# Who copies the turned rows in the expert stage

## What was changed

ScalarE copies both banks of turned rows, high then low, and counts both on one semaphore; VectorE copies neither. TensorE waits for two counts per block.

```diff
@@ scalar
-            def rows_hi(j):
+            def rows(j):
                 act.wait_ge(x_full, j + 1)
-                act.activation(xT[0][:, :, :], x_ps[0][:, :].rearrange("p (k t) -> p k t", k=DC), ACT.Copy).then_inc(x_hi, 1)
+                for a in range(2):
+                    act.activation(xT[a][:, :, :], x_ps[a][:, :].rearrange("p (k t) -> p k t", k=DC), ACT.Copy).then_inc(x_copied, 1)
...
                 act.activation(act_g[:, :], gu_ps[:, 0:HALF_FF], ACT.Silu, scale=1 / WS).then_inc(act_ready, 1)
-                rows_hi(j + 1)
+                rows(j + 1)
                 for n, part in early:
                     split(n, part)
@@ vector
-            def rows_lo(j):
-                dve.wait_ge(x_full, j + 1)
-                dve.tensor_copy(xT[1][:, :, :], x_ps[1][:, :].rearrange("p (k t) -> p k t", k=DC)).then_inc(x_lo, 1)
-
...
                 dve.scalar_tensor_tensor(out=hid[:, :], in0=gu_ps[:, HALF_FF:FF], scalar=1 / WS, in1=act_g[:, :],
                                          op0=ALU.mult, op1=ALU.mult).then_inc(hid_ready, 1)
-                rows_lo(j + 1)
                 for n, part in early:
                     split(n, part)
@@ tensor
-                pe.wait_ge(x_hi, j + 1)
-                pe.wait_ge(x_lo, j + 1)
+                pe.wait_ge(x_copied, 2 * j + 2)
```

More of the change, by code:

```diff
@@ L1834, in experts @@
         x_full = sem("x_full")
-        x_hi = sem("x_hi")
-        x_lo = sem("x_lo")
+        x_copied = sem("x_copied")
         ident_ready = sem("ident_ready")
@@ L1995, in _ @@
             act.preload_act_table(ACT.Silu)
-            def rows_hi(j):
+            def rows(j):
                 act.wait_ge(x_full, j + 1)
-                act.activation(xT[0][:, :, :], x_ps[0][:, :].rearrange("p (k t) -> p k t", k=DC), ACT.Copy).then_inc(x_hi, 1)
+                for a in range(2):
+                    act.activation(xT[a][:, :, :], x_ps[a][:, :].rearrange("p (k t) -> p k t", k=DC), ACT.Copy).then_inc(x_copied, 1)
             def first():
-                rows_hi(0)
+                rows(0)
                 for part in range(2):
@@ L2047, in first @@
             def first():
-                rows_lo(0)
                 for part in range(2):
```

## The computation

```python
MOE_EXPERTS = 32; MOE_TOPK = 2; MOE_FF = 512; D_MODEL = 1024

def expert_block(args):
    xe, e = args
    return (jax.nn.silu(xe @ w_gate[e]) * (xe @ w_up[e])) @ w_down[e]

yb = lax.map(expert_block, (xb, blk_e)).reshape(cap, D)
return jnp.zeros_like(h).at[buf_tok].add(yb * buf_gate[:, None].astype(h.dtype))
```

## Baseline

| what | before |
|---|---|
| median of 3 runs | 2796.16 us |
| lowest and highest | 2793.77 and 2796.41 us |
| the profiled execution, own time | 2789.14 us |
| its span | 2787.4 us |
| TensorE (PE) busy | 2478.0 us, 89% |
| VectorE (DVE) busy | 1590.0 us, 57% |
| ScalarE (ACT) busy | 1467.1 us, 53% |
| GpSimd (POOL) busy | 1117.5 us, 40% |

### Its profile

One profiled execution on the slowest core, in us unless ns is written; L12 is line 12 of the kernel. 1 busy time (PEld: TensorE's weight loads), 2 busy tenths in 40 slices (PEclk: granted clock), 3 DMA queues, 4 the chain that ended last, 5 costly groups with the idle time before them and its releaser, 6 DMA issues. The chain is left out here.

```text
span 2787.4 us, 60855 instructions
## 1 busy us (share of the span) xinstructions
PE 2478.0 (89%) x20997; PEld 1505.2 (54%) x20998; DVE 1590.0 (57%) x2751; ACT 1467.1 (53%) x2197; POOL 1117.5 (40%) x737
## 2 busy tenths in 40 slices
PE   6889869999999999999999969993899999999991
PEld 2455436666666666666666635552445555455451
DVE  3566635454544545454444435655787777876773
ACT  3566536565564656555655612332666555655653
POOL 0000025455454536454554500012475555555551
PEclk9999989999999999999999979995999999999996
DMA  7222128677685858676775863334999899997967
GB/s 255 91 91 91 45 65 157 115 153 143 123 160 109 157 110 159 120 149 116 138 148 107 161 195 134 121 115 161 342 325 342 261 291 305 319 322 227 318 199 267
DMA packets 767094, 502.17 MB, mean 180 GB/s; under 512 B 622482, under 2 KB 640570, under 8 KB 766992
## 3 DMA queue, kind: packets, MB, share of 16 engines
q1 hardware_dynamic: 742544, 458.17, 60.6%
q0 software_dynamic: 24496, 43.30, 6.9%
HBM read 303.82 MB, written 56.74 MB: 129 GB/s over the span
## 5 line engine op out<-in xcount | busy, mean ns | idle before, releaser
L859 POOL TENSOR_TENSOR attend_split<-attend_prob,attend_split 128x1024 f16<-128x1024 f32 (+1 forms) x256 | 601.6, 2371 | 572.7 <-ACT attend_split L909 572.7
L902 ACT ACTIVATE attend_prob<-attend_s_ps,attend_neg_max 128x1024 f32<-128x1024 f32 (+1 forms) x384 | 342.8, 896 | 418.4 <-DVE attend_neg_max L987 418.4
L981 DVE TENSOR_REDUCE attend_mx<-attend_s_ps 128x1 f32<-128x512 f32 (+1 forms) x640 | 395.1, 636 | 194.6 <-PE attend_s_ps L1088 179.8
L98 PE MATMUL attend_o_ps<-attend_v,attend_pT 128*128 128x128 f16 x2304 | 394.1, 220 | 7.7 <-DMA attend_pT<-attend_split 7.1
L100 PE MATMUL attend_o_ps<-attend_v,attend_pT 128*128 128x128 f16 x2304 | 394.2, 220 | 0.0
L99 PE MATMUL attend_o_ps<-attend_v,attend_pT 128*128 128x128 f16 x2304 | 394.1, 220 | 0.0
L909 ACT ACTIVATE attend_split<-attend_prob 128x1024 f16<-128x1024 f32 (+1 forms) x256 | 297.2, 1161 | 4.1
L2106 PE MATMUL experts_gu_ps<-gate_up_hi,experts_xThi 128*64 128x512 f16 x1280 | 256.3, 387 | 46.3 <-DVE gate_up_lo L1792 33.6
L2106 PE MATMUL experts_gu_ps<-gate_up_lo,experts_xThi 128*64 128x512 f16 x1280 | 255.2, 385 | 0.0
L2106 PE MATMUL experts_gu_ps<-gate_up_hi,experts_xTlo 128*64 128x512 f16 x1280 | 254.8, 384 | 0.0
L1940 POOL DMA_INDIRECT x<-experts_y_out,experts_target x80 | 194.8, 2435 | 139.5 <-DVE experts_y_out L2044 110.2
(11 more groups left out here) (285 smaller groups left out, 4941.2 us busy)
## 6 DMA issues: line engine op xcount, KB each, us to landing
shared<-in_w_up SPq DMA_DIRECT2D x64, 1024.0 KB, 7.8
down_raw<-in_w_down SPq DMA_DIRECT2D x64, 1024.0 KB, 9.4
shared<-in_w_gate SPq DMA_DIRECT2D x32, 1024.0 KB, 6.5
gate_raw<-in_w_gate SPq DMA_DIRECT2D x32, 1024.0 KB, 6.4
shared<-in_mod_w SPq DMA_DIRECT2D x8, 2048.0 KB, 8.1
project_x_t<-in_xc SPq DMA_DIRECT2D x9, 1024.0 KB, 8.5
attn<-attend_o_out SPq DMA_DIRECT2D x128, 64.0 KB, 1.6
gate_up_hi<-attn SPq DMA_DIRECT2D x16, 512.0 KB, 3.9
```

Of the source, the lines that this page charges most:

```text
L98: pe.matmul(out, lhs[0], rhs[0], start=first, stop=False)
L859: pool.tensor_tensor(split[part][par][:, 1, :], prob[:, cols[part][0]:cols[part][1]], split[part][par][:, 0, :], ALU.subtract).then_inc(lo ...
L902: act.activation(prob[:, k0:k1], row[:, k0:k1], ACT.Exp, bias=neg_max[:, 1:2], scale=SOFTMAX_SCALE, accum_out=rsum[:, n:n + 1]).then_inc(s ...
L981: step.did(dve.tensor_reduce(mx[:, c:c + 1], s_ps[:, c, 0:SB[c][1]], AX.X, ALU.max))
```

## On the chip

New time over old: 1.0045, so close to no change.

| what | before | after |
|---|---|---|
| median | 2796.16 us (5 runs, 2792.02 to 2796.41) | 2807.17 us (5 runs, 2803.61 to 2808.66) |
| ratio | | 1.0045, 95% interval [1.0035, 1.0056] |
| span of the profiled execution | 2787.4 us | 2805.5 us |
| first to last expert block (start of its gate and up products, 79 steps) | 765.67 us | 777.24 us |

The kernel is slower by 0.45%, some 12.6 us (0.0045 times 2796.16; the interval gives 9.8 to 15.7 us); the two medians are 11.0 us apart. The last row is the one to compare: the expert stage alone grew by 11.57 us. The rest of the 18.1 us between the two spans is ahead of the stage: the first expert block began at 1954.13 us before and at 1960.83 us after.

What follows compares the result with a forecast made beforehand. TensorE sets the pace, held at changes of expert by the last weight split, which hangs on ScalarE. Adding 8.0 us there and perhaps 0.3 us at the start, removing nothing, it predicted 2803.5 us, between 2798.5 and 2808.5.

Steps and rivals of the forecast that it cites:

- the last split of the weights hangs on ScalarE: Change of expert: VectorE's low half waits for ScalarE's high half, idling 0.32 us; TensorE waits 16 times, 31.5 us together.
- its 0.68 us was worth nothing: Row copy taken off VectorE: 0.68 us comes off an engine that was waiting, so gain 0.
- the way to the other side: Two-block experts: VectorE, not ScalarE, was late; 0.2 us gained each, about 2793 us; no chance of its own given.
- The shift of 0.50 us for one copy: ScalarE's second copy shifts the high half, the low half and TensorE's next start by 0.50 us.
- 16 experts times 0.50 us is 8.0 us: Change of expert without a third block: 16 delayed starts of 0.50 us add 8.0 us.
- Removed from the path: nothing: Expert stage: the change takes no time off the critical path, so nothing offsets the added time.
- the other experts have a third block that hides it: Experts beyond the 16: a third block hides the last split of the next expert's weights; no cost counted there.
- falls into its idle time: VectorE's later work: its 0.5 us shift is absorbed by idle time, and the scatter moves with it off the path.
- Start-up: Very start: the two copies run one behind the other, perhaps 0.3 us more.

## Review

### Why the prediction was right in direction and too small

A start, below, is the time from the last gate and up product of one expert to the first of the next.

The main cause of the measured loss (ratio 1.0045, 11.57 us more in the expert stage) is ScalarE's second row copy in the second block of each expert. It stands ahead of the last piece of the next expert's gate and up weights, and it delays that piece, its low half on VectorE and all that VectorE does next by 0.48 us. TensorE pays at 29 starts of an expert: 6.12 us in all at the 16 behind an expert of two blocks, and 4.86 us at the 13 behind an expert of three. A copy of the same length added on ScalarE alone, with VectorE doing all of its old work, made the kernel slower by about as much (ratio 1.0053), and giving only the second block's copy back to VectorE took the loss away (1.0011 with an interval of 1.0000 to 1.0023, and the starts a microsecond under those of the kernel before).

Point by point:

- That the last split of the weights hangs on ScalarE, not on VectorE, was right. VectorE's wait for the high halves went from 58.9 to 113.8 us. With its copy left out and ScalarE's work unchanged the ratio was 1.0005 and the starts behind two blocks stayed where they were (-0.18 us in 16), so its 0.68 us was worth nothing, as forecast; the way to the other side, a gain of 0.2 us at each of 16 starts, wasn't there.
- The shift of 0.50 us for one copy was nearly right: 0.48 us in the trace. The Trainium skill, "ScalarE: Activation LUTs", section "What ACT_TABLE_LOAD costs", says that an ACTIVATE with constant scale and bias, as this copy is, takes 186 ns plus 0.833 ns for each element and that ACTIVATEs back to back overlap by about 93 ns. An estimate by that page is 0.61 us for 512 elements and 0.52 us from one to the next; the trace has 0.59 to 0.60 us and 0.49 us.
- The term "16 experts times 0.50 us is 8.0 us" was 6.12 us, 0.38 us each. The merged wait, for which the prediction had no term ("Removed from the path: nothing"), gave the difference back: that part alone made these starts 0.12 us shorter on average and the kernel faster (0.9983), and with the extra copy but two waits they were 0.47 us longer.
- The step that failed is "the other experts have a third block that hides it", with its twin that the shift of VectorE's later work "falls into its idle time". The third block does hide the weights, but not VectorE's lateness. VectorE goes from the last gate and up piece into two down pieces, 4.5 us together, and comes late to the hidden rows of the third block: they ended 2.11 us behind the gate and up products before, 2.60 us after. TensorE's array doesn't notice, as it turns them 3.2 us behind in both. Its sequencer, which takes the instructions in order and does loop ends and register loads itself, does. It meets the wait for them, and only then the end of the loop and the two register loads that begin the next expert. That put 0.37 us on each of 13 starts, 4.86 us in all. With those loads done an expert earlier the starts fell to 3.56 us, with and without the change, and their part of the loss was gone. In the one expert with four blocks VectorE is long free, the hidden rows end at 0.88 us, and the start stayed at 3.56 us.
- The sign of it stood in a row that the prediction passed over, TensorE's waits without a releaser in the kernel before: 13 starts with 0.89 us of idle time each. That idle time isn't a fixed cost. In these starts the sequencer is the late one, and what made it later made the row longer: 1.26 us each with the change. What made it earlier made the row shorter: one wait fewer, 10.0 us for the 13 instead of 11.6; early loads, 4 waits left of the 13.
- Start-up was put at 0.3 us. TensorE's two waits for the first copied rows grew from 1.1 to 1.6 us, 0.38 us of it ahead of the first product. From there on the filling of the pipeline cost 0.6 us, of which 0.27 us is the first block's own products at a mean granted clock of 0.75 instead of 0.78; whether the change has a part in that clock isn't shown.

Together: 6.1 where 8.0 was forecast, 4.9 where 0 was, 0.6 in the filling of the pipeline: 11.6 us in the expert stage, and 12.6 us [9.8, 15.7] by the ratio. The terms of the prediction add up to 8.3 us, which would be 2804.5 us; the 2803.5 us that it gives are 7.3 us above the kernel before, a slip of 1 us that no term explains. The median of 2807.17 us lies within its range of 2798.5 to 2808.5 us, and 1.0045 times the median before, 2808.7 us, just above it. That the total came so near owes something to luck: the term that was too large, by 1.9 us, took off a part of the one that was missing.

The Trainium skill, "Perfetto Trace Analysis", section "Sequencer Loop", says that an engine instruction is pushed into a queue and waits there for its semaphores, and that control instructions run in the sequencer itself. By its "Tensor Engine Instruction" timeline the sequencer is free once it has pushed. By that the loads could have passed ahead of the wait for the hidden rows, and the 13 starts would not have moved. The trace disagrees: at these 13 starts the first register load came 0.4 or 0.8 us behind the end of the hidden rows on VectorE where that was at 2.11 us, and as long behind it where it was at 2.60 us; the measurement decides. How many waiting instructions the sequencer can leave behind it, no run here shows.

### What to carry to other kernels

Busy shares (VectorE 57%, ScalarE 53% before) didn't say which engine could take the copy; ask which of them the last wait at the change of phase hangs on, in the block where it happens. Follow a shift on an engine off the critical path to its next meeting with the busiest engine, sequencer included: a row of idle time without a releaser ("issue") at the start of a phase is a place where such a shift can come out. Two things are worth trying: register loads for a next phase ahead of the last wait on another engine (in the kernel before, with the loads of 9 experts done so, their starts fell from between 4.32 and 4.53 us to 3.56 us), and one count for two producers in place of two waits (ratio 0.9983).

### What the runs showed of the hardware

- TensorE's sequencer stood at a semaphore wait that its array had no need of yet, and did its register loads after it. Its loop end came 0.06 us behind VectorE's result (2044.31 behind 2044.25 us before, 2052.95 behind 2052.89 us after), 1.0 and 0.5 us ahead of the array's first work on that result. With the register loads of 9 experts done one expert earlier, the starts of these fell by 0.8 to 1.0 us in the kernel before and by 1.1 to 1.4 us in the changed one, to 3.56 us, at which blocks follow each other within an expert.
- One semaphore wait fewer ahead of a matmul made the starts 0.12 us shorter on average (1.92 us in the 16 behind two blocks, 1.57 us in the 13 behind three), although the value to wait for then had to be computed as 2*j+2.
- A second copy of 128x512 from PSUM, issued right behind the first on ScalarE, moved the next instruction by 0.48 us in all 29 experts measured, though one copy takes 0.60 us.
